# A decoder layer on eight cores: weights stored by partition and loaded behind the first rows, attention values of four head pairs side by side, and an earlier load of the first heads

**Profile.** One profiled execution on the slowest core, in us unless ns is written; L12 is line 12 of the kernel. 1 busy time (PEld: TensorE's weight loads), 2 busy tenths in 40 slices (PEclk: granted clock), 3 DMA queues, 4 the chain that ended last, 5 costly groups with the idle time before them and its releaser, 6 DMA issues.

```text
span 1434.7 us, 23137 instructions; the slowest of 8 cores (1423.7 to 1434.7 us)
## 1 busy us (share of the span) xinstructions
PE 1255.0 (87%) x6975; PEld 603.6 (42%) x7064; DVE 576.5 (40%) x1002; ACT 737.3 (51%) x1358; POOL 304.4 (21%) x320
## 2 busy tenths in 40 slices
PE   2857987888887788778999999998999999999998
PEld 1334444444443334444433333454444444444443
DVE  6425455445542244999511112264411411311420
ACT  4536555645555887667999999643301300300310
POOL 4133152151150124584411011232000000000000
PEclk9989999999998987888999999999999999999999
DMA  9972953854546954252765645589712002002001
GB/s 199 185 93 89 150 101 93 150 101 111 75 74 138 171 159 120 75 170 57 159 127 110 128 87 95 173 249 226 117 45 73 1 31 87 0 30 88 1 30 59
DMA packets 112534, 151.57 MB, mean 106 GB/s; under 512 B 40192, under 2 KB 84224, under 8 KB 111648
## 3 DMA queue, kind: packets, MB, share of 16 engines
q1 hardware_dynamic: 83136, 109.23, 32.2%
q0 software_dynamic: 29280, 40.87, 16.3%
HBM read 130.03 MB, written 45.96 MB: 123 GB/s over the span
## 4 chain that ended last, share of the span: by engine, by line
PE 69%; ACT 8%; issue 6%; DVE 6%; DMA 5%; POOL 2%; SPq 2%; another core or an unknown queue 1%; ACTq 0%; DVEq 0%; POOLq 0%
PE pp L922 15%; PE pp L932 15%; PE pp L849 8%; PE pp L884 8%; PE pp L716 4%; PE pp L702 4%; PE pp L724 3%; PE pp L903 2%; PE pp L788 2%; DMA arena<-xr 2%; ACT arena L1054 2%; ACT arena L1063 1%; ACT arena L977 1%; POOL arena L1454 1%; DMA h_d<-arena 1%
## 5 line engine op out<-in xcount | busy, mean ns | idle before, releaser
L1063 ACT ACTIVATE arena<-pp,arena 128x1024 bf16<-128x1024 f32 (+7 forms) x384 | 295.6, 919 | 31.6 <-PE pp L849 27.9
L1089 ACT ACTIVATE arena<-pp 128x512 f32<-128x512 f32 x128 | 76.4, 597 | 315.3 <-PE pp L922 313.6
L922 PE MATMUL pp<-arena 128*128 128x512 bf16 x1003 | 222.3, 381 | 1.1
L932 PE MATMUL pp<-arena 128*128 128x512 bf16 x1004 | 220.6, 379 | 1.0
L849 PE MATMUL pp<-arena 96*128 96x512 bf16 (+3 forms) x640 | 187.8, 362 | 23.3 <-ACT arena L1063 12.9
L884 PE MATMUL pp<-arena 128*65 128x512 bf16 (+3 forms) x640 | 189.4, 365 | 16.9 <-DVE arena L1309 10.8
L1454 POOL TENSOR_TENSOR arena<-arena 64x512 bf16<-64x512 f32 x64 | 99.9, 1562 | 288.6 <-DMA arena<-rd_d 282.6
L922 PEld LDWEIGHTS pp<-arena 128*128 128x128 bf16 x1024 | 100.5, 98 | 122.0 <-issue 2.2
L932 PEld LDWEIGHTS pp<-arena 128*128 128x128 bf16 x1024 | 100.0, 98 | 121.0
L1358 DVE TENSOR_TENSOR arena<-arena 128x512 bf16<-128x512 f32 x128 | 88.7, 693 | 136.5 <-ACT arena L1089 136.5
L1294 DVE TENSOR_TENSOR arena<-arena 128x128 bf16<-128x128 bf16 x128 | 39.7, 315 | 220.2 <-ACT arena L1063 220.1
(11 more groups left out here) (151 smaller groups left out, 1452.7 us busy)
## 6 DMA issues: line engine op xcount, KB each, us to landing
arena<-xr SPq DMA_DIRECT2D x48, 512.0 KB, 8.4
arena<-w_ff POOLq DMA_DIRECT2D x16, 1024.0 KB, 15.5
arena<-rd_d SPq DMA_DIRECT2D x32, 256.0 KB, 4.0
h_d<-arena SPq DMA_DIRECT2D x16, 512.0 KB, 8.5
arena<-h_d SPq DMA_DIRECT2D x16, 512.0 KB, 3.5
out<-arena SPq DMA_DIRECT2D x16, 512.0 KB, 2.6
vf_d<-arena SPq DMA_DIRECT2D x128, 32.5 KB, 5.6
va_d<-arena SPq DMA_DIRECT2D x8, 520.0 KB, 13.0
```

Source lines behind the costliest of these rows:

```text
L922: mm = e.matmul(ps[b], lhsT=W13[:, kk, f * 128:(f + 1) * 128], rhs=hnT4[:, c, kk, :], start=(kk == 0), stop=(kk == 7))
L932: mm = e.matmul(ps[b], lhsT=hid3[:, f, j * 128:(j + 1) * 128], rhs=w2_rows(f)[:, half * 512:(half + 1) * 512], start=(f == 0), stop=(f == 31))
L1063: e.activation(out=pf[:, i0 * 128:1024], in_=pairs[p][:, i0 * 128:1024], func=AF.Exp, scale=rkB3[:, n, h:h + 1]).then_inc(e_done, 1)
L1089: e.activation(out=rl[n % 2], in_=ps[b], func=AF.Relu).then_inc(free[b], 1)
```

**Starting point.**

| | before |
|---|---|
| median of 3 runs | 1440.76 us (1439.15 to 1441.96) |
| profiled execution, its own time | 1436.25 us |
| span of its slowest core (0) | 1434.7 us |
| spans of the other cores | 1423.7 to 1428.8 us |
| PE busy / ACT / DVE / POOL | 1255.0 / 737.3 / 576.5 / 304.4 us |
| PE L702 (products of qa and ka), idle for the weights | 11.5 us |
| PE L716 (va), idle for the weights | 2.7 us |
| PE busy in 0 to 35, 35 to 60, 60 to 100 us | 9.65 of 35, 21.89 of 25, 24.03 of 40 us |
| DMA share in the same stretches | 0.95, 1.25, 0.98 |
| DMA issues: `vf_d<-arena` x128 | 32.5 KB each, 5.6 us to landing |

**Task.**

```python
xn = rms_norm(h, norm_mix_g)
proj = jnp.einsum('bsd,de->bse', xn, w_in)          # 1024 -> 2592
qa, ka, va, c_q, c_kv, k_rope = jnp.split(proj, cuts, axis=-1)
qa = rms_norm(qa, qnorm_a_g); ka = rms_norm(ka, knorm_a_g)
out_a = dilated_attention(qa, ka, va, rel_bias)     # 8 heads, three strided windows
qb = rms_norm(c_q) @ w_uq                           # 8 heads of 96
kv = rms_norm(c_kv) @ w_ukv                         # 64 of key, 64 of value per head
# rms_norm of qb, kb; rope on their last 32
out_b = causal_block_attention(qb, kb, vb)
h = h + concat(out_a, out_b) @ w_o
h = h + square(relu(rms_norm(h) @ w_ff1)) @ w_ff2
```

**Patch.**

- The weights are arranged in DRAM by partition: a partition's part of a load is one run of memory (for the key weights 4,096 float32), where it was eight rows of 512. The same holds for `w_o`, `w_ff1` and `w_ff2`. The order of the input weights on GpSimd's queue stays; the two halves of `w_ukv` are two loads, where they were four.
- All input weights but the first (`ck`) are issued when the first four rows of x have landed.
- VectorE's angle computation (21 operations) is cut in three parts, the second and third after the first two transposes' outputs; the tables made from it (`tab`) come after the sixth slot of chunk 0 (two products of ka in), where they came ahead of the first.
- The values of the four head pairs of kind A lie side by side in SBUF and DRAM. A block's values go out in one DMA of 1,040-byte runs, where four DMAs of 260-byte runs did it; `load_piece` reads them in runs of 260 bytes, where it read 4,160 bytes per partition.
- In the last chunk `pre` comes after the eighth slot of the chunk, where it came after the fifteenth, and the values of kind A are computed and stored last.

```diff
+W_PARTS = (("ck", 8 * 288), ("ka", 8 * 512), ("cq", 8 * 768), ("uk", 2 * 512), ("uv", 2 * 512), ("va", 8 * 512),
+           ("uq", 6 * 768), ("qa", 8 * 512))
...
+        elif s < 7:
             out += [lambda j=j: va(s, j) for j in range(2)]
         out += [lambda t=t: kb(s, t) for t in range(4)]
-        out += [lambda j=j: va(s, j) for j in range(0 if own else 2, 4)]
+        if s < 7:
+            out += [lambda j=j: va(s, j) for j in range(0 if own else 2, 4)]
         out += [lambda: kb_stats(s)]
         if own:
             out += [lambda: cq_stats(M)]
         out += [lambda j=j: vb(s, j) for j in range(4)]
+        if s == 7:
+            out += [lambda j=j: va(s, j) for j in range(4)]
...
-    O.add("tab")
     for s in range(8):
         main = slots(s)
         side = rows(s + 1) if s < 7 else []
@@ -255,7 +260,9 @@
         for k, fn in enumerate(main):
             fn()
             O.turn()
-            if s == 7 and k == 14:
+            if s == 0 and k == 5:
+                O.add("tab")
+            if s == 7 and k == 7:
...
-    w_in = din("w_in", [D, 2592])
-    w_uq = din("w_uq", [768, 768])
-    w_ukv = din("w_ukv", [256, 1024])
-    w_o = din("w_o", [D, D])
-    w_ff1 = din("w_ff1", [D, 4096])
-    w_ff2 = din("w_ff2", [4096, D])
+    w_mix = din("w_mix", [128, sum(n for _, n in W_PARTS)])
+    w_o = din("w_o", [2, 128, 8 * 512])
+    w_ff1 = din("w_ff1", [8, 128, 8 * 512])
+    w_ff2 = din("w_ff2", [8, 128, 4 * 1024])
...
-    va_d = scratch("va_d", [4, 128, 32, 130])
-    vf_d = scratch("vf_d", [4, 32 * 8, 16 * 130])
+    va_d = scratch("va_d", [128, 32, 4, 130])
+    vf_d = scratch("vf_d", [32 * 8, 16, 4, 130])
...
-        VaS = [A.b16(4 * 4 * 130).rearrange("p (a n d) -> p a n d", a=4, n=4, d=130) for _ in range(2)]
+        VaS = [A.b16(4 * 4 * 130).rearrange("p (n a d) -> p n a d", n=4, a=4, d=130) for _ in range(2)]
...
-        def dve_trig(q, e):
-            at = [0]
+        def dve_trig(q, e, part):
+
+            at = [0, 11, 16][part]
 
             def done(i):
+                nonlocal at
                 i.then_inc(prep, 1)
-                at[0] += 1
-                q.wait_ge(prep, at[0])
-                return at[0]
-
-            q.wait_ge(con_sp, 80)
-            done(e.tensor_copy(out=ptf, in_=pti))
-            done(e.tensor_tensor(out=r3(ang, 16), in0=ptf.unsqueeze(2).to_broadcast([128, 32, 16]),
-                                 in1=invf_row.unsqueeze(1).to_broadcast([128, 32, 16]), op=ALU.mult))
-            for n, shift in enumerate((0.0, PI / 2)):
-                rr = rrs[n]
+                at += 1
+                q.wait_ge(prep, at)
+
+            if part == 0:
+                q.wait_ge(con_sp, 80)
+                done(e.tensor_copy(out=ptf, in_=pti))
+                done(e.tensor_tensor(out=r3(ang, 16), in0=ptf.unsqueeze(2).to_broadcast([128, 32, 16]),
+                                     in1=invf_row.unsqueeze(1).to_broadcast([128, 32, 16]), op=ALU.mult))
+            n, shift = (1, PI / 2) if part else (0, 0.0)
+            rr = rrs[n]
+            if part < 2:
                 done(e.tensor_scalar(out=posi, in0=ang, scalar1=1.0 / (2 * PI), scalar2=0.5 + shift / (2 * PI),
                                      op0=ALU.mult, op1=ALU.add))
                 done(e.tensor_copy(out=nf, in_=posi))
@@ -1111,6 +1119,7 @@
                 done(e.scalar_tensor_tensor(out=rr, in0=nf, scalar=-C2, in1=rr, op0=ALU.mult, op1=ALU.add))
                 if n:
                     done(e.tensor_scalar(out=rr, in0=rr, scalar1=shift, scalar2=None, op0=ALU.add))
+            if part != 1:
...
+                    if n < 2:
+                        dve_trig(q, e, n + 1)
...
-            def w_cols(W3, c0, c1, done):
-                e.dma_start(out=W3, in_=w_in[:, c0:c1].rearrange("(k p) c -> p k c", p=128)).then_inc(done, 16)
-
-            w_cols(Wck3, 2304, 2592, w_ck)
-            w_cols(Wka3, 512, 1024, w_ka)
-            w_cols(Wcq3, 1536, 2304, w_cq)
-            skv = w_ukv.rearrange("(k p) (h t d) -> p k h t d", p=128, t=2, d=64)
-            for kk in range(2):
-                e.dma_start(out=r3(Wuk3[:, kk, :], 64), in_=skv[:, kk, :, 0, :]).then_inc(w_ukv_in, 16)
-                e.dma_start(out=r3(Wuv3[:, kk, :], 64), in_=skv[:, kk, :, 1, :]).then_inc(w_ukv_in, 16)
-            w_cols(Wva3, 1024, 1536, w_va)
-            e.dma_start(out=Wuq3, in_=w_uq.rearrange("(k p) c -> p k c", p=128)).then_inc(w_uq_in, 16)
-            w_cols(Wqa3, 0, 512, w_qa)
+            c0 = 0
+            for (_, n), W3, done in zip(W_PARTS, (Wck3, Wka3, Wcq3, Wuk3, Wuv3, Wva3, Wuq3, Wqa3),
+                                        (w_ck, w_ka, w_cq, w_ukv_in, w_ukv_in, w_va, w_uq_in, w_qa)):
+                if c0 == W_PARTS[0][1]:
+
+                    for i in range(4):
+                        q.wait_ge(x_in[i], 16)
+                e.dma_start(out=W3.rearrange("p k c -> p (k c)"), in_=w_mix[:, c0:c0 + n]).then_inc(done, 16)
+                c0 += n
...
-                        e.dma_start(out=Wo3[:, :, cs], in_=w_o[:, cs].rearrange("(k p) c -> p k c", p=128)).then_inc(wo_in, 16)
+                        e.dma_start(out=Wo3[:, :, cs], in_=r3(w_o[g], 512)).then_inc(wo_in, 16)
                     e.dma_start(out=W13[:, :, g * 512:(g + 1) * 512],
-                                in_=w_ff1[:, g * 512:(g + 1) * 512].rearrange("(k p) c -> p k c", p=128)).then_inc(w1_in[g], 16)
+                                in_=r3(w_ff1[g], 512)).then_inc(w1_in[g], 16)
...
-                e.dma_start(out=dst, in_=w_ff2[g * 512:(g + 1) * 512, :].rearrange("(f p) c -> p f c", p=128)).then_inc(w2_in[g], 16)
+                e.dma_start(out=dst, in_=r3(w_ff2[g], 1024)).then_inc(w2_in[g], 16)
...
-                e.dma_start(out=P["VF"][:, half].rearrange("p r d -> p (r d)"),
-                            in_=vf_d[pair][128 * half:128 * half + 128, :]).then_inc(la_in[i], 16)
+                e.dma_start(out=P["VF"][:, half], in_=vf_d[128 * half:128 * half + 128, :, pair, :]).then_inc(la_in[i], 16)
             else:
                 nb = slice(16 * (piece - 5), 16 * (piece - 4))
-                e.dma_start(out=P["V"][:, nb, :], in_=va_d[pair][:, nb, :]).then_inc(lv_in[i], 16)
+                e.dma_start(out=P["V"][:, nb, :], in_=va_d[:, nb, pair, :]).then_inc(lv_in[i], 16)
...
-                    for pair in range(4):
-                        dst = bass.AP(vf_d.tensor, (pair * 32 + 4 * s + j) * 128 * 130, [[130, 16], [16 * 130, 8], [1, 130]])
-                        e.dma_start(out=dst, in_=VaS[s % 2][:, pair, j, :]).then_inc(va_out[s % 2], 16)
+                    dst = bass.AP(vf_d.tensor, (4 * s + j) * 128 * 520, [[520, 16], [16 * 520, 8], [1, 520]])
+                    e.dma_start(out=dst, in_=VaS[s % 2][:, j].rearrange("p a d -> p (a d)")).then_inc(va_out[s % 2], 16)
                     if j == 3:
-                        e.dma_start(out=va_d[:, :, 4 * s:4 * s + 4, :].rearrange("a p n d -> p a n d"), in_=VaS[s % 2]).then_inc(va_out[s % 2], 16)
+                        e.dma_start(out=va_d[:, 4 * s:4 * s + 4], in_=VaS[s % 2]).then_inc(va_out[s % 2], 16)
...
-        LT_NEED, VA_OUT = 16 * 9, 16 * 17
+        LT_NEED, VA_OUT = 16 * 9, 16 * 5
...
+    def by_partition(w):
+        return w.reshape(-1, 128, w.shape[1]).transpose(1, 0, 2).reshape(128, -1)
```

More of the change, by code:

```diff
@@ L231, in slots @@
             out += [lambda t=t: cq(M, t) for t in range(6)]
-        else:
+        elif s < 7:
             out += [lambda j=j: va(s, j) for j in range(2)]
         out += [lambda t=t: kb(s, t) for t in range(4)]
-        out += [lambda j=j: va(s, j) for j in range(0 if own else 2, 4)]
+        if s < 7:
+            out += [lambda j=j: va(s, j) for j in range(0 if own else 2, 4)]
         out += [lambda: kb_stats(s)]
@@ L747, in pe_p @@
                     _, s, ft, b, u, n, _ = t
-                    q.wait_ge(w_ukv_in, 64)
+                    q.wait_ge(w_ukv_in, 32)
                     q.wait_ge(free[ctr_use[s][0]], ctr_use[s][1] + 1)
@@ L1142, in dve_p @@
             e.memset(ones1, 1.0).then_inc(con_ms, 1)
-            dve_trig(q, e)
+            dve_trig(q, e, 0)
             for t in plan_p:
@@ L1176, in dve_p @@
                         q.wait_ge(va_out[s % 2], VA_OUT * (s // 2))
-                    dst = VaS[s % 2][:, :, j, :].rearrange("p a (h d) -> p a h d", d=65)[:, :, :, 0:64]
+                    dst = VaS[s % 2][:, j, :, :].rearrange("p a (h d) -> p a h d", d=65)[:, :, :, 0:64]
                     e.tensor_copy(out=dst, in_=ps[b].rearrange("p (a h d) -> p a h d", h=2, d=64)).then_inc(free[b], 1)
@@ L1412, in gp_p @@
                         q.wait_ge(va_out[s % 2], VA_OUT * (s // 2))
-                    one = VaS[s % 2].rearrange("p a n (h d) -> p a n h d", d=65)[:, :, :, :, 64]
-                    e.tensor_copy(out=one, in_=seen[:, 4 * s:4 * s + 4].unsqueeze(1).unsqueeze(3).to_broadcast([128, 4, 4, 2])).then_inc(va_one, 1)
```

(17 more changed lines are left out.)

**Effect.** Faster: a run takes 0.65% less time than it did.

| | before | after |
|---|---|---|
| median of 11 runs each | 1440.76 us | 1431.25 us |
| ratio, 95% interval | 1 | 0.9935 (0.9919 to 0.9951) |
| profiled execution, its own time | 1436.25 us | 1434.89 us |
| its slowest core, span | core 0, 1434.7 us | core 5, 1433.4 us |

The kernel is 0.65% faster, 9.4 us, where 16 us were forecast. The two profiled executions lie only 1.4 us apart: that of before was 4.5 us under its median, that of after 3.6 us over. So the traces are used here for where time goes, and the ratios for how much it is. All ratios and means leave out the executions in which one die ran some per cent longer at a lower granted clock (1 of 11 before, 2 of 11 after).

What follows compares the result with a forecast made beforehand. The prediction took the DMA engines to bound the first 90 us, with TensorE waiting for the last weights. It summed start 11 + change of stages 6 - attention 1 = 16 us, giving 1425 us, range 1413 to 1436.

Steps and rivals of the forecast that it cites:

- The start: First 90 us, bound by the DMA engines: what they save brings TensorE forward, together about 11 us.
- loads of weights in long runs: Input weights' queue at the start: its 60.7 us of DMA engine time falls 10 to 15%, 6 to 9 us.
- fewer value stores: Chunk 0's value stores at the start: a quarter of the packets saves the DMA engines 3 to 4 us.
- rows of x land earlier: Start: rows of x land earlier without the weights beside them, but the weights then start later; no separate size.
- late weights as the danger: Rival: held-back weights too late for ka and cq, short-run loads delay attention's denominators; 1448 us, chance of slower 0.07.
- The tables: VectorE before the first key products: the move takes about 6 us off the path, some returning when ka's evictions are delayed.
- The change of stages: Start of attention: loads issued seven products sooner remove most of TensorE's 9.0 us wait for the first head's values, 6 us.
- Attention: Attention stage: values' loads break into 260-byte runs, on queues with room and well ahead of use; 1 us lost.

**Why the prediction was right in direction and too large.**

**The measured gain, and what makes it.** 0.65% comes from the values laid side by side and the new order of the last chunk. The whole change measured 0.9935 and, in a second timing, 0.9940 of the time before; the weights' part with the moved tables and angles, run alone in the same rounds, measured 1.0001 (0.9982 to 1.0021). With only the values' layout undone the gain was gone (0.9993), with only the last chunk's order undone about half remained (0.9965); these two were timed on another chip. The forecast, 1425 us in a range of 1413 to 1436, has the measured 1431.25 us inside its range, but in part by luck: its largest term, 11 of the 16 us, hardly came, and the layout of the values brought something in another stage that was not counted.

**The start: 11 us forecast, 0 to 2 us found.** This is the step that failed: loads of weights in long runs and fewer value stores were to free the DMA engines and bring TensorE 11 us forward. The forecast took the first 90 us as bound by the DMA engines throughout, so that whatever they save TensorE gets. They saved more than thought: the weights' queue fell from 60.7 to 47.1 us of the 16 engines' time (13.6 us or 22%, forecast 6 to 9 us from 10 to 15%, a share that no row stood behind), and chunk 0's block-wise value stores from 7.4 to 1.9 us (2,041 packets at 0.058 us against 512 at 0.059, over 16 engines). The stop of 11 us for the last weights went, and with it a fall of the granted clock: from 60 to 100 us it was 0.74 on the slowest core before and 0.95 after, so fewer products ran at the lower of the two levels, 1.2 GHz. Part of that fall came sooner instead: from 35 to 60 us, behind the longer idle time at the start, the clock was 0.93 to 1.00 before and 0.80 to 0.87 after on the eight cores. Against that, the same change made the first transpose 7.9 us later (16.6 to 24.5 us, median of the cores), and the delay grew to 15.0 us at the first kb product (keys of the dense heads, after those of the dilated heads, ka, and the latent queries, cq). What was won at the end of the stretch had been spent at its beginning: qa, the queries of the dilated heads and the last products to need weights, started at 88.2 us against 87.6, chunk 1 1.7 us sooner, chunk 7 0.8 us sooner.

The two savings were also not there to be added. With the input weights read and issued as before, and the rest of the change kept, the stop for the last weights was at most 3.2 us, against 8.0 to 12.9 us before, the first transpose stood at 17.3 us and chunk 1 began at 101.9 us, 6.7 us sooner than before. With the weights changed and the values' layout left as it was, qa started at 88.3 us and chunk 1 at 107.0 us, as in the whole change. Either part clears the stop or most of it; the weights' part also delays the start, which costs 5.0 us at chunk 1 against leaving it out.

**Why the first transpose came later.** The forecast had rows of x land earlier without the weights beside them. They landed later. ScalarE's first instruction, which waits for row 0, started at 10.6 us before and 14.4 us after on the median core; on the slowest core of each:

```profile
10.32 1.28 ACT L959 ACT_TABLE_LOAD   x1 [10.32 <-DMA arena<-xr]
```

```profile
15.30 1.28 ACT L964 ACT_TABLE_LOAD   x1 [15.30 <-DMA arena<-xr]
```

One set of weights, those of ck (the latent keys), is still issued ahead of everything, and its packets have grown from 576 bytes at 0.082 us to 4,608 bytes at 0.55 us, against 0.2 us for a packet of x. A row is 128 packets, 8 for each of the 16 DMA engines. If an engine takes one of x and one of weights in turn, a row needs by this estimate 8 x 0.28 = 2.3 us before and 8 x 0.75 = 6 us after; the difference, 3.7 us, is what the median cores show. (Packet times are means over the trace's DMA records of core 4, 5 to 25 us.) The Trainium skill (DMA: Bandwidth & Descriptors, section Queues, rings and completion order) says that an engine goes round between the queues at the granularity of whole packets; the trace agrees with the estimate, if each packet of the profile counts as one. The run with all weights issued at once points the same way: there rows of x came 7 and 11 us apart, beside weights of 8,192 bytes at 0.72 us and more, and the time went to 1.0005. With the input weights as before the first row was back at 10.9 us. The turns themselves were not seen, though, and single cores of kernels with the large ck packets got their first row at 10.1 to 11.8 us; the split of ck's packets alone was not tried.

The other part was GpSimd. It issues the weights and also normalizes the rows, in one order. While it waited for four rows and then issued seven loads (3.71 us), row 0 lay ready: ScalarE was done at 19.2 us, the normalization came at 23.92 us. With row 0 normalized ahead of that wait, and nothing else changed, the first transpose came at 20.1 us, qa at 84.2 instead of 88.2 us, and the ratio was 0.9911 (0.9886 to 0.9937), in other rounds than the 0.9935. The forecast named late weights as the danger, and ka and cq did not wait for them; it did not ask what else stands in the queue that waits.

**The tables: "6 us off the path, some returns".** These are VectorE's tables of angles, moved from ahead of the first products to behind two of ka. All of the 6 us returned, as they stop VectorE either ahead of ka or within it: cq starts at 57.4 us with the tables late and 57.8 us with them early. They even cost 2.3 us by the first kb product, for the rotation of the keys waits for them.

**The change of stages: 6 us forecast, 4.7 us found, but not from the order alone.** The wait of 9.0 us for the first head's values is gone. From chunk 7 to attention the median core takes 35.9 us instead of 40.6. The forecast gave this to the earlier loads. With the old order put back the wait was only 3.9 to 7.0 us, as the values' layout had cut eight stores ahead of the loads to two, and the stretch took 35.6 us; with the old layout put back it took 35.8 us. So either is enough, and the two do not add. And the layout did a second thing that the forecast lacked: with 16 short stores back in a row, SyncE's queue was busy 15.07 us, the bias tables behind it came late, VectorE stood up to 7.5 us in the midst of the dense heads' masks, and these heads took 100.4 us instead of 95.4. In two kernels where the stores stood in two rows of eight the heads took 96.4 us (the kernel before) and 99.9 us (the weights' part alone), so against the kernel before the layout gains 1 us here and not 5. The forecast counted the stores as DMA time in chunk 0, where beside the new weights nothing waited for it (qa at 88.3 us without the layout); their price was in the issuing.

**Attention: 1 us lost forecast, about 4.5 us found.** The three kernels run with the old values' layout spent 138.8 to 139.9 us in the dilated heads on the median core, the seven executions with the new one 141.8 to 145.1 us; the means are 139.3 and 143.8 us. A load of values cost GpSimd twice the time to issue, core 4 before and after:

```profile
499.30 0.53 POOL L1552 DMA_DIRECT2D arena<-va_d  x1
```

```profile
495.40 1.18 POOL L1558 DMA_DIRECT2D arena<-va_d  x1
```

Sixteen such loads add 10 us to GpSimd, which also prepares keys there. Whether the issuing or the short runs on the DMA engines cost the 4.5 us was not told apart. The Trainium skill (DMA: Bandwidth & Descriptors, section Specifications) puts 512 bytes as the least that moves at line rate; the trace agrees in so far as a stored packet of 260 bytes took 0.058 us and one of 1,040 bytes 0.059 us, four times the bytes in the same time (core 4, 45 to 90 us). Size alone does not set it: in the kernel before the 1,040-byte packets of another store of values, `va_d`, took 0.181 us.

**The sum.** Forecast 11 + 6 - 1 = 16 us, measured 9.4 us. By the runs it is about 0 for the weights and tables, and 9 us for values and last chunk, the loss in the dilated heads taken off. That is the slowest core. The mean of the eight cores gained 4.0 us, which is nearer to what the stages add up to (5.5 us gained by the start of attention, up to 1 us in the first dense heads, 3.6 us lost in the dilated ones); the rest is that the slowest core stood 4.2 instead of 7.7 us above the mean, and why is open. How the gain splits is only roughly known, as the runs with one part undone were timed on another chip: by their ratios undoing one part cost 8.3 us (the values: 0.0058 x 1,437) and 4.3 us (the order), by the mean of the cores 2.3 and 1.2 us, and the two overlap, as each takes part of the same wait.

**What to carry to other kernels.**

A load in longer runs saved time on the DMA engines here (60.7 to 47.1 us), but beside its large packets a transfer that was needed at once came later (first row 10.6 to 14.4 us); order the two, or keep the first weights in small pieces. A wait put into an engine's queue to hold loads back also holds the arithmetic behind it, so place it after the work that is ready. Where stores stand in one queue ahead of the next stage's loads, look at their number: for the same bytes sixteen took 15.07 us to issue and four 3.46 us. Two savings that clear the same stop do not add up. And when the metric is the slowest of eight cores, compare the mean of the cores too: here it gained 4.0 us where the slowest gained 7.5 us.

**What the runs showed that was not expected.**

- The size of one transfer's packets showed in how late another came. Rows of x beside weights in 8 KB packets came 7 to 11 us apart, where before, beside weights in packets of 576 to 1,024 bytes, no row past the first made ScalarE wait more than 1.3 us.
- An issue on SyncE is not of one price. The same value store took 0.54 us for the shortest, 0.96 us on average in a train of 16, and 3.36 us for the longest (core 0, values stored as before).
- Beside the new weights nobody waited in the first 100 us for what the value stores of chunk 0 had saved (5.5 us of DMA time), while their fewer issues were worth up to 5 us in the first dense heads. Beside the old weights the start did gain, 6.7 us at chunk 1 together with the moved tables.
- About half of the gain of the slowest core does not show in the average core: in the rounds that ran both kernels the slowest core gained 7.5 us, the mean of the eight 4.0 us.
